# Layer 0 attention: one list of events for each engine, cut by head

### What does this kernel compute?

```python
z = h @ w_in_e[i]
...
a_out = nsa_attention(aq, apply_rope(aq, cos, sin), akc, avc,
                      apply_rope(aks, cos, sin), avs, apply_rope(akw, cos, sin), avw, gates,
                      cmp_pe_k[i], cmp_pe_v[i], cmp_k_w1[i], cmp_k_w2[i], cmp_v_w1[i], cmp_v_w2[i])
b_out = swa_sink_attention(bq, bk, bv, sinks[i])
mix = jnp.concatenate([a_out, b_out], axis=-1).astype(x.dtype)
x = x + mix @ w_out_e[i]
...
h = rms_norm(x, ffn_norm[layer])
gate, up = jnp.split(h @ w_gate_up[layer], 2, axis=-1)
x = x + (jax.nn.silu(gate) * up) @ w_down[layer]
```

### Which lines change?

Each engine gets a list of its own: `PE_0`, `ACT_0` and `DVE_0`. The events are cut finer: maximum, exponents, scaling, transposes and copies are now per head (a second index, 0 or 1), and the rotation of the second attention's queries is cut into two halves (`RQ`) with the keys apart (`RK`). Drains of transposed blocks (`D`) are placed on either engine by name. Two weight units, their transposes and splits that stood ahead of the common list are now in the lists. All four units of the first half of the output projection (`out`) are in the TensorE list; three were in the common list, and the fourth came behind it. The number of arithmetic operations is the same but for the rotation that is cut in two.

```diff
-HEADS_0 = [("BT", 0), ("S", 0), ("X", 0), ("BT", 1), ("unit", 2, 2), ("E", 0), ("S", 1), ("unit", 2, 3), ("X", 1),
-           ("take", 2), ("GEXP",), ("E", 1), ("KW",), ("GATES",), ("M", 0), ("hi", 1), ("M", 1), ("M", 2), ("prep", 7),
-           ("SC", 0), ("M", 3), ("H1",), ("lo", 1), ("S", 2), ("T", 0), ("hi", 2), ("unit", 3, 0),
-
...
-           ("X", 7), ("E", 7), ("PV", 5), ("CMP", 2), ("SC", 6), ("T", 6), ("out", 0), ("ROPE", 1), ("MIX", 2),
-           ("hi", 11), ("lo", 10), ("prep", 8), ("prep", 9), ("prep", 10), ("S", 8),
-
...
-           ("X", 11), ("E", 11), ("SC", 10), ("T", 10), ("out", 2), ("hi", 15), ("lo", 14), ("PV", 10), ("MIX", 6),
-
-           ("SC", 11), ("T", 11), ("hi", 16), ("lo", 15), ("PV", 11), ("MIX", 7)]
+PE_0 = [("unit", 2, 0), ("prep", 5), ("prep", 4), ("unit", 2, 1), ("prep", 6), ("unit", 2, 2), ("S", 0),
+PE_0 = [("unit", 2, 0), ("prep", 5), ("prep", 4), ("unit", 2, 1), ("prep", 6), ("unit", 2, 2), ("S", 0),
+        ("unit", 2, 3), ("S", 1), ("M", 0), ("M", 1), ("M", 2), ("M", 3), ("T", 0, 0), ("prep", 7), ("unit", 3, 0),
+        ("HT",), ("T", 0, 1), ("S", 2), ("unit", 3, 1), ("unit", 3, 2), ("KV",), ("T", 1, 0), ("S", 3),
+        ("unit", 3, 3), ("T", 1, 1), ("PV", 0), ("CS",), ("unit", 4, 0), ("S", 4), ("T", 2, 0), ("PV", 1),
+        ("T", 2, 1), ("unit", 4, 1), ("S", 5), ("T", 3, 0), ("T", 3, 1), ("PV", 2), ("unit", 4, 2), ("unit", 4, 3),
+        ("T", 4, 0), ("PV", 3), ("S", 6), ("T", 4, 1), ("T", 5, 0), ("CT",), ("CMP", 0), ("CMP", 1), ("T", 5, 1),
+        ("S", 7), ("prep", 10), ("prep", 8), ("T", 6, 0), ("PV", 4), ("S", 8), ("T", 6, 1), ("out", 0, 0), ("S", 9),
+        ("T", 7, 0), ("PV", 5), ("T", 7, 1), ("PV", 6), ("prep", 9), ("CMP", 2), ("T", 8, 0), ("S", 10), ("T", 8, 1),
+        ("PV", 7), ("CMP", 3), ("S", 11), ("T", 9, 0), ("PV", 8), ("T", 9, 1), ("out", 0, 1), ("T", 10, 0),
+        ("T", 10, 1), ("PV", 9), ("T", 11, 0), ("T", 11, 1), ("PV", 10), ("PV", 11), ("out", 0, 2), ("out", 0, 3)]
+
+ACT_0 = [("hi", 2, 1), ("D", 2), ("hi", 2, 2), ("D", 5), ("hi", 2, 3), ("D", 6), ("E", 0, 0), ("take", 2), ("GEXP",),
+         ("E", 0, 1), ("E", 1, 0), ("hi", 3, 0), ("hi", 3, 1), ("H1",), ("C", 0, 0), ("hi", 3, 2), ("E", 1, 1),
+         ("hi", 3, 3), ("HX",), ("hi", 4, 0), ("C", 0, 1), ("hi", 4, 1), ("E", 2, 0), ("hi", 4, 2), ("E", 2, 1),
+         ("C", 1, 0), ("KVC",), ("hi", 4, 3), ("C", 1, 1), ("E", 3, 0), ("take", 3), ("E", 3, 1), ("hi", 5, 0),
+         ("C", 2, 0), ("CEXP",), ("C", 2, 1), ("E", 4, 0), ("E", 4, 1), ("C", 3, 0), ("E", 5, 0), ("C", 3, 1),
+         ("E", 5, 1), ("hi", 5, 1), ("C", 4, 0), ("take", 4), ("C", 4, 1), ("E", 6, 0), ("C", 5, 0), ("CTC",),
+         ("E", 6, 1), ("hi", 5, 2), ("C", 5, 1), ("MH", 0), ("MH", 1), ("D", 10), ("E", 7, 0), ("E", 7, 1),
+         ("hi", 5, 3), ("hi", 6, 0), ("C", 6, 0), ("C", 6, 1), ("E", 8, 0), ("E", 8, 1), ("C", 7, 0), ("C", 7, 1),
+         ("hi", 6, 1), ("D", 9), ("E", 9, 0), ("E", 9, 1), ("MH", 2), ("MH", 3), ("C", 8, 0), ("C", 8, 1),
+         ("E", 10, 0), ("E", 10, 1), ("C", 9, 0), ("MH", 4), ("C", 9, 1), ("E", 11, 0), ("E", 11, 1), ("C", 10, 0),
+         ("C", 10, 1), ("MH", 5), ("C", 11, 0), ("C", 11, 1), ("MH", 6), ("MH", 7), ("hi", 6, 2), ("hi", 6, 3)]
+
+DVE_0 = [("KS",), ("D", 3), ("lo", 2, 1), ("lo", 2, 2), ("BT", 1), ("lo", 2, 3), ("D", 4), ("BT", 0), ("X", 0, 0),
+         ("X", 0, 1), ("take", 2), ("X", 1, 0), ("GATES",), ("KW",), ("SC", 0, 0), ("lo", 3, 0), ("X", 1, 1),
+         ("SC", 0, 1), ("D", 7), ("lo", 3, 1), ("lo", 3, 2), ("X", 2, 0), ("X", 2, 1), ("SIG",), ("SC", 1, 0),
+         ("lo", 3, 3), ("SC", 1, 1), ("lo", 4, 0), ("SC", 2, 0), ("X", 3, 0), ("SC", 2, 1), ("lo", 4, 1),
+         ("lo", 4, 2), ("take", 3), ("X", 3, 1), ("MASK",), ("lo", 4, 3), ("SC", 3, 0), ("X", 4, 0), ("X", 4, 1),
+         ("SC", 3, 1), ("lo", 5, 0), ("SC", 4, 0), ("X", 5, 0), ("X", 5, 1), ("SC", 4, 1), ("CSOFT",), ("take", 4),
+         ("SC", 5, 0), ("X", 6, 0), ("X", 6, 1), ("RQ", 0), ("SC", 5, 1), ("RK",), ("SC", 6, 0), ("X", 7, 0),
+         ("X", 7, 1), ("ML", 0), ("D", 8), ("SC", 6, 1), ("ML", 1), ("SC", 7, 0), ("X", 8, 0), ("X", 8, 1),
+         ("RQ", 1), ("SC", 7, 1), ("X", 9, 0), ("SC", 8, 0), ("X", 9, 1), ("SC", 8, 1), ("lo", 5, 1), ("X", 10, 0),
+         ("X", 10, 1), ("SC", 9, 0), ("ML", 2), ("SC", 9, 1), ("ML", 3), ("X", 11, 0), ("X", 11, 1), ("SC", 10, 0),
+         ("ML", 4), ("SC", 10, 1), ("SC", 11, 0), ("SC", 11, 1), ("ML", 5), ("lo", 5, 2), ("ML", 6), ("lo", 5, 3),
+         ("ML", 7), ("lo", 6, 0), ("lo", 6, 1), ("lo", 6, 2), ("lo", 6, 3)]
 number("norm0", range(4))
-number("prep0", (0, 1, 2, 3, 6, 4, 5))
-for _kind, *_at in HEADS_0:
+number("prep0", range(4))
+for _kind, *_at in PE_0:
     if _kind == "prep":
         number("prep0", _at)
     elif _kind == "T":
-        number("attn0", (2 * _at[0], 2 * _at[0] + 1))
+        number("attn0", (2 * _at[0] + _at[1],))
     elif _kind in ("HT", "KV", "CS", "CT"):
         number(_kind, range(2 if _kind == "CS" else 1))
...
         split(FIRST["w_in_e", 2] + 1)
-        drain("prep0", range(0, 4))
-        split(FIRST["w_in_e", 2] + 2)
+        drain("prep0", (0,))
         take("w_in_e", 1, (z0, *COLS["w_in_e"][0][1]), done=LAST["w_in_e", 1])
-        split(LAST["w_in_e", 2])
-        drain("prep0", (6, 4, 5))
...
+        def drain_0(k):
+
+            f = FILL["prep0", k]
+            act.wait_ge(t_filled, f + 1)
+            n.activation(reg[:, 2 * k:2 * k + 2, :].rearrange("p b t -> p (b t)"), ps[:, TB + f % 2, :], ACT.Copy)\
+             .then_inc(t_drained[f % 2], 1)
...
+        def exponents_0(p, h):
+
+            exponents("attn0", 2 * p + h)
+            k = INST["attn0"][2 * p].get("sink")
+            if h and k is not None:
+                act.wait_ge(sem("sink_shift"), k // 2 + 1)
+                n.activation(esink[:, k:k + 2, :], esink[:, k:k + 2, :], ACT.Exp).then_inc(sem("esink"), 1)
...
+        def keys_0(chunks, at, row, ready):
+
+            wait_taken("w_in_e", chunks)
+            rotate(heads(z0[:, :, at:at + P]), [kd[:, :, row:row + 2, 0, :], kd[:, :, row:row + 2, 1, :]], rope, 2, 32)
+            dve.sem_inc(sem(ready), 1)
+
+        def queries_0(k):
+
+            wait_taken("w_in_e", 5)
+            src = heads(z0[:, :, 1304 + 256 * k:1560 + 256 * k])
+            rotate(src, [src], rope_q, 4, 32)
+            dve.sem_inc(sem("bq_ready"), 1)
+
+        def maximum_0(p, h):
 
             i = INST0["attn0"] + 2 * p
...
+            k = INST["attn0"][2 * p].get("sink")
+            ins = masked("attn0", 2 * p + h)
+            if k is None:
+                ins.then_inc(max_ready, 1)
+            elif h:
+                link(ins)
+                link(v.tensor_tensor(negm[:, i:i + 2, :], negm[:, i:i + 2, :],
+                                     bc(nsink[:, k:k + 2].unsqueeze(2), [P, 2, 2]), ALU.min))
+                dve.sem_inc(max_ready, 2)
+                v.tensor_tensor(esink[:, k:k + 2, :], negm[:, i:i + 2, :],
+                                bc(sinks[:, k:k + 2].unsqueeze(2), [P, 2, 2]), ALU.add).then_inc(sem("sink_shift"), 1)
...
+        def factors_0(p):
...
+        def scale_0(p, h):
+
+            if h == 0:
+                factors_0(p)
+            k = INST0["attn0"] + 2 * p + h
+            v.tensor_scalar(prob[:, k % 4, 0:P], prob[:, k % 4, 0:P], fac[:, k, 0:1], None, ALU.mult)
+            v.tensor_scalar(prob[:, k % 4, 256:512], prob[:, k % 4, 256:512], fac[:, k, 1:2], None, ALU.mult)\
+             .then_inc(probs_ready, 1)
...
-        unit("w_in_e", 2, d + 2, 0)
-        pe.wait_ge(sem("ks_ready"), 1)
-        pe.wait_ge(sem("cmp_dup"), 1)
-        transpose_blocks("prep0", (6, 4))
-        unit("w_in_e", 2, d + 2, 1)
-        transpose_blocks("prep0", (5,))
+
+        def emptied(f):
+
+            pe.wait_ge(t_drained[f % 2], f // 2 + 1)
...
                     unit("w_in_e", at[0], DENSE["w_in_e"] + at[0], at[1])
                 elif what == "out":
-                    for kk in range(2 * at[0], 2 * at[0] + 2):
+                    for kk in range(2 * at[1], 2 * at[1] + 2):
                         pe.wait_ge(mix_lo, lows(PAIR0["attn0"] + kk))
-                    unit("w_out_e", 0, DENSE["w_out_e"], at[0], mix_halves("attn0"))
+                    unit("w_out_e", 0, DENSE["w_out_e"], at[1], mix_halves("attn0"))
                 elif what == "prep":
-                    pe.wait_ge(sem("kw_ready" if at[0] == 7 else "b_ready"), 1)
+                    name, count = {4: ("cmp_dup", 1), 5: ("cmp_dup", 1), 6: ("ks_ready", 1), 7: ("kw_ready", 1),
+                                   8: ("bq_ready", 1), 9: ("bq_ready", 2), 10: ("bk_ready", 1)}[at[0]]
...
-                        drained(FILL["prep0", 6])
-                    if at[0] == 2:
-                        drained(FILL["prep0", 7])
+                    for k in {0: (0, 1, 2, 3, 6), 2: (7,), 8: (8, 10), 10: (9,)}.get(at[0], ()):
+                        emptied(FILL["prep0", k])
                     if at[0] == 8:
```

(109 more changed lines are left out.)

### What does the profiler show before the change?

One profiled execution on the slowest core, in us unless ns is written; L12 is line 12 of the kernel. 1 busy time (PEld: TensorE's weight loads), 2 busy tenths in 40 slices (PEclk: granted clock), 3 DMA queues, 4 the chain that ended last, 5 costly groups with the idle time before them and its releaser, 6 DMA issues. The chain is left out here.

```text
span 991.0 us, 14602 instructions
## 1 busy us (share of the span) xinstructions
PE 902.5 (91%) x5540; PEld 766.4 (77%) x5540; DVE 633.6 (64%) x1157; ACT 486.6 (49%) x905; POOL 81.9 (8%) x87
## 2 busy tenths in 40 slices
PE   4998668999999999999999999998997789889887
PEld 3766446999998878776899999886886478668755
DVE  4685755655565458876655556447877947787454
ACT  4345453554554344476544545334545734455651
POOL 3000000000000000000000000004643000220010
PEclk9999879999999999999999999999999999999799
DMA  8653103566656656523656556557752026533101
GB/s 333 194 196 108 42 22 92 167 186 193 193 171 216 190 168 213 169 86 107 189 169 197 190 171 214 190 154 195 247 172 105 1 69 205 167 108 125 45 1 43
DMA packets 96789, 148.71 MB, mean 150 GB/s; under 512 B 6272, under 2 KB 59680, under 8 KB 96592
## 3 DMA queue, kind: packets, MB, share of 16 engines
q1 hardware_dynamic: 94512, 140.50, 44.3%
q10 hardware_dynamic: 1296, 4.87, 1.5%
q0 software_dynamic: 912, 2.41, 1.0%
HBM read 146.71 MB, written 1.05 MB: 149 GB/s over the span
## 5 line engine op out<-in xcount | busy, mean ns | idle before, releaser
L1135 DVE TENSOR_TENSOR w_lo<-w_raw,w_hi 128x1024 fp32r<-128x1024 f32 (+1 forms) x261 | 311.0, 1212 | 129.3 <-ACT w_hi L678 125.0
L678 ACT ACTIVATE w_hi<-w_raw 128x1024 fp32r<-128x1024 f32 (+1 forms) x261 | 266.0, 1041 | 141.4 <-DMA w_raw<-in_w_gate_up 54.1
L1916 PE MATMUL ps<-hT_hi,w_lo 128*128 128x256 f32 x704 | 199.6, 284 | 2.5 <-DVE w_lo L1135 1.9
L1918 PE MATMUL ps<-hT_lo,w_hi 128*128 128x256 f32 x704 | 199.2, 283 | 0.0
L1917 PE MATMUL ps<-hT_hi,w_hi 128*128 128x256 f32 x704 | 199.2, 283 | 0.0
L1916 PE MATMUL ps<-w_hi,hT_lo 128*128 128x512 f32 (+3 forms) x448 | 179.0, 400 | 10.3 <-DVE w_lo L1135 3.5
L1917 PE MATMUL ps<-w_hi,hT_hi 128*128 128x512 f32 (+3 forms) x448 | 172.7, 386 | 0.0
L1918 PE MATMUL ps<-w_lo,hT_hi 128*128 128x512 f32 (+3 forms) x448 | 172.6, 385 | 0.0
L1916 PEld LDWEIGHTS ps<-hT_hi,w_lo 128*128 128x128 f32 x704 | 135.1, 192 | 3.2 <-ACT z L747 2.1
L1917 PEld LDWEIGHTS ps<-hT_hi,w_hi 128*128 128x128 f32 x704 | 135.1, 192 | 0.0
L1918 PEld LDWEIGHTS ps<-hT_lo,w_hi 128*128 128x128 f32 x704 | 135.1, 192 | 0.0
(11 more groups left out here) (235 smaller groups left out, 1126.1 us busy)
## 6 DMA issues: line engine op xcount, KB each, us to landing
w_raw<-in_w_gate_up SPq DMA_DIRECT2D x176, 256.0 KB, 4.4
w_raw<-in_w_down SPq DMA_DIRECT2D x44, 512.0 KB, 4.3
w_raw<-in_w_in_e SPq DMA_DIRECT2D x38, 512.0 KB, 4.8
w_raw<-in_w_qkv_o SPq DMA_DIRECT2D x24, 512.0 KB, 4.0
w_raw<-in_w_in_o SPq DMA_DIRECT2D x20, 512.0 KB, 3.6
w_raw<-in_w_out_e SPq DMA_DIRECT2D x16, 512.0 KB, 3.4
w_raw<-in_w_out_o SPq DMA_DIRECT2D x16, 512.0 KB, 3.5
w_raw<-in_w_in_e SPq DMA_DIRECT2D x8, 268.0 KB, 6.6
```

The source lines that it names most:

```text
L678: n.activation(w_hi[:, u % RING, 0:size], w_raw[:, u % RING, 0:size], ACT.Copy).then_inc(hi_ready, 1)
L1135: v.tensor_tensor(w_lo[:, u % RING, 0:size], w_raw[:, u % RING, 0:size], w_hi[:, u % RING, 0:size].bitcast(F32), ALU.subtract).then_inc(lo ...
L1916: m.matmul(o, lhs[1], rhs[0], start=start, stop=False)
L1918: return m.matmul(o, lhs[0], rhs[1], start=False, stop=stop)
```

### How fast was the old version?

| what | value |
|---|---|
| median of three runs | 999.8 us (994.66 to 1000.66) |
| the profiled execution | 992.83 us |
| its span | 991.0 us |
| TensorE busy | 902.5 us, 91% of the span |
| VectorE busy | 633.6 us, 64% |
| ScalarE busy | 486.6 us, 49% |
| mean granted TensorE clock | 0.976 of full speed |

### What did the forecast say?

The attention was taken as bound by the order of events, the remainder by TensorE. Of about 32 us (26.4 idle, 5 to 7 slow clock) half was expected: 999.8 - 15.3 = 984.5 us, between 975 and 995.

### What happened to the run time?

Faster: a run takes 3.6% less time than it did.

| | before | after |
|---|---|---|
| median | 997.23 us | 961.36 us |
| lowest to highest | 991.13 to 1000.66 us | 956.25 to 961.75 us |
| the profiled execution, its span | 992.83, 991.0 us | 961.17, 959.4 us |
| TensorE busy | 902.5 us, 91% | 892.7 us, 93% |
| VectorE busy | 633.6 us, 64% | 633.1 us, 66% |

The median fell by 35.9 us; the ratio is 0.9635 with a 95% interval of 0.9573 to 0.9697. The work is the same: VectorE's busy time differs by 0.5 us. Only when things happen differs. The two profiled executions differ by 992.83 - 961.17 = 31.7 us, less than the medians: executions of the kernel before beside the last two experiments ran from 989.68 us at a mean granted clock of 0.981 to 999.37 us at 0.966, and the profiled one is among the quicker ones.

What follows compares the result with a forecast made beforehand.

Steps and rivals of the forecast that it cites:

- The direction and the place: Faster, by changes between about 40 and 158 us in layer 0's attention; chance 0.68 for faster by over 1%.
- I expect half: In layer 0's attention, half of about 32 us (26.4 idle, 5 to 7 slow clock) is won: 15 to 16 us.
- The limit that did not bind: In the attention, shared buffers still tie each pair to the pair two before it; no size of its own.
- The cause of the waits: TensorE waits for a pair's maximum or scaling: 6.11 us behind a whole query rotation on VectorE, then 2.38 and 3.64 us.
- The finer cut: In the attention, per-head events let the second head's maximum overlap the first head's exponents; no size of its own.
- The clock: Granted clock falls to 0.79 in the attention; at full clock TensorE's work there is some 5 to 7 us less.
- The way to the slower side: Lists cross badly, five weight splits behind the last mix delay the output projection: 1006 us; slower by over 1%: 0.06.

Runs made afterwards that it cites:

- the last two experiments: Kernel after with the old order up to pair 4, heads joined, rotation whole: 969.87 us; kernel after with four weight splits back between pairs 8 to 11: 964.26 us.

### Why was the prediction wrong?

The direction and the place were right, the size was not: 15.3 us of gain were forecast, to 984.5 us, and 35.9 us came, from 997.23 to 961.36 us, below the range.

**The main cause.** On engines that take their lists in order, long waits and long pieces stood ahead of the next head pair's maximum, scaling or scores, so the last pairs ran nearly one after the other. The new order spaces them: the split of a finished pair comes two pairs later, weighted values come behind the next pair's transposes, and four more weight splits and one more output unit stand behind the last pair. From the scores of pair 6 to the end of the attention TensorE stood idle for 24.1 us before and 3.3 us after. With only the order of these last six pairs changed, heads joined, the rotation whole and the first half of the list as before, the kernel was 26.3 us faster of the 35.9 us (21 to 31 us by the interval). The rest was not taken apart; in the trace of that run 3.2 us of it lie ahead of pair 6's scores and 4.7 us behind them, where TensorE waits 5.91 us behind the whole rotation.

**The step that failed** is the term "I expect half" of about 32 us that could go. What could go was larger: from 36 us to the end of the attention TensorE was idle for 29.6 us and not 26.4 us, which counted only 78 to 158 us, and the low clock cost 9.8 us and not 5 to 7 us (busy 105.45 us before, 95.65 us after, for the same products). The prediction's own rows give more than its 5 to 7 us as well: 20.41 us at a clock of 0.93 and 33.25 us at 0.79 are an estimated 1.4 + 7.0 = 8.4 us longer than at the full clock. Of the 29.6 + 9.8 = 39.4 us, 33.7 us were won by the end of the attention, 86% and not half; of the idle time alone it is 23.9 of 29.6 us, 81%. The half was not taken from any row. What the trace of before offered instead is the work that bounds a better order: in the 93.07 us from 78 us to the end of the attention VectorE had 54.93 us of work, and TensorE 66.62 us at a mean clock of 0.85, an estimated 57 us at the full clock. After, the stretch takes 59.35 us, with TensorE busy for 56.07 us (94%) and VectorE for 51.50 us (87%), so it came close to what the work itself takes.

**The limit that did not bind.** The prediction held the gain down with the shared buffers, which tie each pair to the pair two before it. In the trace after, TensorE's idle pieces are at most 1.11 us from 78 us on, so the four probability buffers and two score banks suffice for this order.

**The cause of the waits** was named in part. The rotation ahead of a scaling was seen. The larger one was not: VectorE stood 18.6 us in the mix splits (the low halves of finished head pairs), waiting for a pair's weighted values, most of them with the next pair's maximum listed behind. TensorE's waits alone do not show that, since they are put down to what it waited for itself: a scaling or a maximum. With five mix entries moved later in the old list, four of them to behind the next pair's maximum, the kernel was 10.7 us faster; VectorE still waited 10.5 us in them. When the whole rotation and the take of an input chunk were moved as well, the gain was 9.6 us, no more: a 4.97 us wait for a weight split behind the rotation took the place of the wait for a scaling.

**The finer cut** was expected to let two heads overlap. With the heads of pairs 1 to 11 joined again the kernel was still 33.0 us faster than before, against 35.9 us, and the attention ended 2.3 us later in the trace; the cut by head is not what made most of the gain. Whether it made any is open, as the intervals overlap. How much the halves of the rotation bring was not tried alone. With the whole rotation in the new order of the last pairs, TensorE waited 5.91 us for a scaling behind it, a wait that the kernel after does not have.

**The clock** was rightly seen to come back with the idle time, and it has a price of its own. With 100 products whose results are thrown away put into the waits, and the order of before, the granted clock went from 0.85 to 0.98 from 78 us to the end of the attention, and the median fell by 6.4 us; in the traces 4.6 us of it are seen, from pair 6's scores to the end of the attention. In the kernel after the clock is 1.00 from 78 us to the end of the attention. The two levels are seen in the products of 512 columns behind the 6.11 us wait of the kernel before. They start 0.43 us apart at first, with a granted clock of 0.50 from 112 to 115 us, and 0.23 us apart further on: 1.2 and 2.4 GHz. In the line of the stretch the clock stands behind the busy times of the five engines; the lines below it begin with start and duration.

```profile
112.00:115.00 3.00, 3.00 (x9) 2.32 (x9) 2.32 (x4) 1.75 (x4) 0.00 (x0) 0.50 0.00 0
```

```profile
112.38 0.63 PE L1917 MATMUL ps<-w_hi,hT_hi 128*128 128x512 f32 x1
112.81 0.63 PE L1918 MATMUL ps<-w_lo,hT_hi 128*128 128x512 f32 x1
...
115.49 0.39 PE L1916 MATMUL ps<-w_hi,hT_lo 128*128 128x512 f32 x1
115.72 0.40 PE L1917 MATMUL ps<-w_hi,hT_hi 128*128 128x512 f32 x1
```

The page "TensorE: Matmul & The Clock Gate" of the Trainium skill, in "Part 1: The HAM clock gate", says that the lower level is the default and that activity lifts it. The run with extra products agrees with the second half, by its 0.98 against 0.85; no run here shows which level is the default.

**The way to the slower side**, weight splits left behind the last pair that would hold up the output projection, did not happen: TensorE's work on the output units covers them, and its busy time from 120 to 137 us is 17.00 of 17 us. The prediction counted five of them behind the last mix; the list has six behind the last scaling, four of these behind the last mix. With four of them put back between the pairs the kernel took 964.26 us, which is not told apart from 961.36 us by the intervals, with the end of the attention 3.6 us later in the trace.

**Left open**: behind the attention the profiled execution after took 822.1 us and the one before 819.9 us. Whether 2 us were given back there or this is the spread of executions (956.25 to 961.75 us after) was not tested. The medians differ by 35.9 us and the two profiled executions by 31.7 us, so the traces account for the latter; the 4.2 us between are within the spread of the kernel before (991.13 to 1000.66 us).

### What carries over to other kernels?

When several engines walk through lists in order, look at the waits of the engine that feeds the bottleneck, not only at the bottleneck's: a wait of 18.6 us on VectorE, with the next pair's maximum listed behind it, was one handle here. To size a new order, divide the work of each engine by the length of the stretch and take the fullest engine as the bound, rather than a share of the idle time; add the price of the low clock in the waiting stretch. Here single entries moved by hand gave 10 us and then only traded one wait for another, while the last six pairs ordered as a whole gave 26 us.

### What did the runs show of the hardware?

- Work whose result is thrown away made the kernel faster. The extra products held the granted clock at 0.98 instead of 0.85 from 78 us to the end of the attention, and the median fell by 6.4 us (4.6 us of it seen in the traces), although 32 of them took 7.31 us in a wait of 6.11 us.
- An extra 128x128 product in float32 cost 7.31 / 32 = 0.23 us at a granted clock of 1.00 (107.64 to 114.95 us) and left two records in the trace; 32 of them are more than the wait of 6.11 us holds.
- Two single executions can be some us apart ahead of anything that was changed: at the scores of pair 6, ahead of the first extra product, the profiled execution with the extra products was 2.8 us later than that of the kernel before, with a granted clock of 0.94 from 36 us on where the other had 0.97. Such traces are better compared from the place of the change on.
